# Block 0's first normalization on VectorE, two gaps later, and Q and K kept in DRAM in blocks of 1024 columns

### What is the reference?

```
p = x @ w_in                    # 1024 -> q | k | v | u | gate_b | gate_c, 512 columns each
attn = mixed_dilated_attention(q, k, v)   # 8 heads of 64; (window, dilation) = (128,1), (512,4), (2048,16)
                                          # o = sum_i o_i * softmax(lse)_i, ALiBi bias
conv = gate_b * conv3(gate_c * u)         # depthwise, width 3, centred
mix  = concat(rms(attn)*g_attn, rms(conv)*g_conv) @ w_o
x = LN1(alpha*x + mix)
x = LN2(alpha*x + (silu(x @ w_gate) * (x @ w_up)) @ w_down)   # 2816 wide
```

### Which lines change?

Block 0's tiles 0 and 1 get LN1 from VectorE as tiles 2 and 3 have it. `ap1` of tile tt is placed at gap 4*tt + 8 and not 4*tt + 6; cast and transpose follow it by two gaps for all four, which is two gaps later for tiles 2 and 3 and one gap earlier for tiles 0 and 1. The buffers x1g and x1h change places in the ring, and the wait ahead of tile 3 is on the last scores, not on the last store of the attention's result. The DRAM scratch of Q and K is laid out in blocks of 1024 columns, so that a row of a block is 2 KB and the rows of a block stand together; loads of Q (4 KB a row) and K (8 KB a row) are split into pieces of 2 KB, and a store of 512 columns writes 1 KB a row as before.

```diff
--- before.py
+++ after.py
@@ -24,7 +24,7 @@
 NB = NOWN // 512
 NX1, NX2 = 7, 3
 RATE, HOLD = 1.43, 30
-ON_DVE = ((0, 2), (0, 3))
+ON_DVE = ((0, 0), (0, 1), (0, 2), (0, 3))
 
 NKV = 18
 XSEQ = [(0, n) for n in range(2, 10)] + [(1, n) for n in (2, 3, 4, 5, 6, 7, 10, 11, 8, 9)] + [(0, n) for n in range(4, 10)]
@@ -483,9 +483,9 @@
                 n = 2 * tt + half
                 self.take("mix", 0, tt, half, pair=(n + 1) % 3)
                 self.lead += [(2 * n + 1, ("mix", 0, tt, half)), (2 * n + 2, ("mxe", 0, tt, half))]
-            at = 4 * tt + 6
+            at = 4 * tt + 8
             self.lead.append((at, ("ap1", 0, tt)))
-            self.lead += [(at + (2 if (0, tt) in ON_DVE else 5), (op, 0, tt)) for op in ("cast", "tr")]
+            self.lead += [(at + 2, (op, 0, tt)) for op in ("cast", "tr")]
         self.lead += [(5, ("xl2", 0, 3)), (18, ("al", 1))] + [(2 * k - 4, ("wdl", k)) for k in range(6, 11)]
         self.lead.sort(key=lambda it: it[0])
         for tb in range(NB):
@@ -596,8 +596,8 @@
     gcol_d = dt("gcol", [128, 8], F32, kind="ExternalInput").ap()
     lnp_d = dt("lnp", [128, 4 * D], F32, kind="ExternalInput").ap()
     yo = dt("yo", [NOWN, D], F32, kind="ExternalOutput").ap()
-    qs = dt("qs", [4, 128, NOWN], BF16, kind="Internal").ap()
-    ks = dt("ks", [4, 128, NOWN + 2 * HALO], BF16, kind="Internal").ap()
+    qs = dt("qs", [4, NOWN // 1024, 128, 1024], BF16, kind="Internal").ap()
+    ks = dt("ks", [4, NOWN // 1024 + 2, 128, 1024], BF16, kind="Internal").ap()
     vs = dt("vs", [2, 4, WIN, 192], BF16, kind="Internal").ap()
     ys = dt("ys", [4, 128, NOWN], BF16, kind="Internal").ap()
     ats = dt("ats", [4, 128, NOWN], BF16, kind="Internal").ap()
@@ -708,7 +708,7 @@
     x1h, = over(("a_At", "a_At"), row("x1h"))
     x1T, hT_hi = over(("a_PT", "a_PT"), ("x1T", [128, 8, 512], BF16), ("hThi", [128, 2, 512], BF16))
     x2 = [t[:] for t in (x2a, x2b, x2c)]
-    x1 = [t[:] for t in (x1a, x1c, x1d, x1h, x1e, x1f, x1g)]
+    x1 = [t[:] for t in (x1a, x1c, x1d, x1g, x1e, x1f, x1h)]
     x1b = lambda tb, tt: (x1bt if tb else x1bt0)[:, (4 * tb + tt) % 3]
     wr23, sg, ob = ([t[:, i] for i in range(2)] for t in (wr_t, sg_t, ob_t))
     hT = lambda f: hT_lo[:, f, :] if f < 20 else hT_hi[:, f - 20, :]
@@ -1086,10 +1086,10 @@
                     w.wait_ge(s_win[1], 16)
                     for s, use in P1.kq_need[ui, "q"].items():
                         w.wait_ge(s_st[s], 16 * use)
-                    e.dma_start(out=Qp[lp][:], in_=qs[hp, :, q0:q0 + HQ]).then_inc(s_q[lp], 16)
+                    e.dma_start(out=Qp[lp].rearrange("p (b n) -> p b n", n=1024), in_=qs[hp, q0 // 1024:(q0 + HQ) // 1024].rearrange("b p n -> p b n")).then_inc(s_q[lp], 16)
                     for s, use in P1.kq_need[ui, "k"].items():
                         w.wait_ge(s_st[s], 16 * use)
-                    e.dma_start(out=Kp[lp][:], in_=ks[hp, :, k0:k0 + 2 * HQ]).then_inc(s_k[lp], 16)
+                    e.dma_start(out=Kp[lp].rearrange("p (b n) -> p b n", n=1024), in_=ks[hp, k0 // 1024:(k0 + 2 * HQ) // 1024].rearrange("b p n -> p b n")).then_inc(s_k[lp], 16)
                 elif t[0] == "sty":
                     p = t[1]
                     kind, c, n, j, i, b = prods[p]
@@ -1188,7 +1188,7 @@
                     if tb:
                         w.wait_ge(s_a1n, k - 1)
                     elif tt == 3:
-                        w.wait_ge(s_ats, 16 * len(UNITS))
+                        w.wait_ge(s_S, NG)
                     w.wait_ge(s_mmx, 2 * kk - 1)
                     e.scalar_tensor_tensor(out=zb[:, hsl], in0=pp[u][:, 0, :], scalar=rs[tb % 2][:, 2 * tt:2 * tt + 1], in1=x2[xs][:, hsl], op0=ALU.mult, op1=ALU.add).then_inc(s_mxd, 1)
                     w.wait_ge(s_mmx, 2 * kk)
@@ -1582,9 +1582,9 @@
                     w.wait_ge(*ev_sem(p))
                     g0 = c * 4096 + (n - 2) * 512
                     if kind == "k":
-                        dst = ks[j, :, HALO + g0:HALO + g0 + 512]
+                        dst = ks[j, g0 // 1024 + 1, :, g0 % 1024:g0 % 1024 + 512]
                     else:
-                        dst = qs[j, :, g0:g0 + 512]
+                        dst = qs[j, g0 // 1024, :, g0 % 1024:g0 % 1024 + 512]
                     e.dma_start(out=dst, in_=st[s]).then_inc(s_st[s], 16)
                 elif t[0] == "stv":
                     p = t[1]
@@ -1609,7 +1609,7 @@
                     w.wait_ge(s_init, 1)
                     if t[1] == 0:
                         for hp in range(4):
-                            e.dma_start(out=ks[hp, :, 0:HALO], in_=z[:, 0:HALO]).then_inc(s_zero, 16)
+                            e.dma_start(out=ks[hp, 0], in_=z[:, 0:HALO]).then_inc(s_zero, 16)
                     else:
                         for hp in range(4):
                             e.dma_start(out=vs[0, hp, 0:HALO, :].rearrange("(p r) e -> p (r e)", r=8), in_=z[:, 0:8 * 192]).then_inc(s_zero, 16)
```

### Where does the old version spend its time?

One profiled execution on the slowest core, in us unless ns is written; L12 is line 12 of the kernel. 1 busy time (PEld: TensorE's weight loads), 2 busy tenths in 40 slices (PEclk: granted clock), 3 DMA queues, 4 the chain that ended last, 5 costly groups with the idle time before them and its releaser, 6 DMA issues.

```text
span 3199.9 us, 53607 instructions; the slowest of 8 cores (3167.7 to 3199.9 us)
## 1 busy us (share of the span) xinstructions
PE 3089.5 (97%) x18624; PEld 1499.0 (47%) x18624; DVE 1550.3 (48%) x2322; ACT 965.0 (30%) x1277; POOL 1146.8 (36%) x789
## 2 busy tenths in 40 slices
PE   7989899998998989999999999999999999999998
PEld 3435555554555434444444444444444444444443
DVE  2226678575777744334343443343434443434333
ACT  1117677775777511111111111111111111111110
POOL 1302233040365644343442543424424334244230
PEclk9999999999999999999999999999999999999999
DMA  9798788779689564543434435434353354343531
GB/s 191 128 211 210 168 193 177 191 169 214 151 199 213 163 172 119 184 145 109 168 122 152 142 99 178 145 109 167 118 163 135 106 172 144 116 161 112 171 109 70
DMA packets 364181, 493.27 MB, mean 154 GB/s; under 512 B 174224, under 2 KB 288912, under 8 KB 361488
## 3 DMA queue, kind: packets, MB, share of 16 engines
q1 hardware_dynamic: 228224, 355.81, 35.6%
q0 software_dynamic: 53088, 81.33, 13.8%
q10 hardware_dynamic: 82608, 52.71, 6.9%
HBM read 433.19 MB, written 99.61 MB: 167 GB/s over the span
## 4 chain that ended last, share of the span: by engine, by line
PE 85%; DMA 5%; SPq 2%; issue 2%; ACT 2%; DVE 2%; POOL 1%; ACTq 0%; DVEq 0%; POOLq 0%
PE ps L888 38%; PE ps L900 19%; PE ps L932 12%; PE ps L874 6%; PE ps L990 4%; PE ps L928 3%; PE ps L960 3%; DMA vs<-a_vst 2%; DMA a_win<-w_in 1%; DMA a_st<-w_o 1%; ACT a_PT L1105 1%; DMA a_Vt<-vs 1%; SPq L1599 0%; SPq L1651 0%; SPq L1648 0%
## 5 line engine op out<-in xcount | busy, mean ns | idle before, releaser
L932 PE MATMUL ps<-a_xT,a_win 128*128 128x512 bf16 x2624 | 615.2, 384 | 62.1 <-DVE a_hb L1316 20.6
L888 PE MATMUL ps<-c_x1T,a_win 128*128 128x512 bf16 x2816 | 625.5, 379 | 0.0
L888 PE MATMUL ps<-c_x1T,c_wr 128*128 128x512 bf16 x2784 | 619.0, 379 | 0.0
L1036 ACT ACTIVATE c_sg<-ps 128x512 f32<-128x512 f32 x352 | 210.4, 598 | 1255.5 <-PE ps L888 1255.5
L1232 DVE TENSOR_TENSOR c_hTlo<-ps,c_sg 128x512 bf16<-128x512 f32 x320 | 221.1, 691 | 736.0 <-PE ps L888 731.9
L888 PEld LDWEIGHTS ps<-c_x1T,a_win 128*128 128x128 bf16 x2816 | 274.9, 98 | 330.4
L1105 ACT ACTIVATE a_PT<-ps 128x1024 bf16<-128x1024 f32 x384 | 388.2, 1024 | 122.6 <-PE ps L960 115.1
L888 PEld LDWEIGHTS ps<-c_x1T,c_wr 128*128 128x128 bf16 x2784 | 271.8, 98 | 326.9
L932 PEld LDWEIGHTS ps<-a_xT,a_win 128*128 128x128 bf16 x2624 | 251.9, 98 | 350.7 <-issue 85.4
L1438 POOL TENSOR_TENSOR sc<-sc,mhalf 128x1 f32<-128x1 f32 x128 | 78.7, 615 | 838.9 <-DVE sc L1147 838.3
L1355 DVE TENSOR_TENSOR a_PT<-a_PT,a_et 128x1024 bf16<-128x1024 bf16 x384 | 316.1, 836 | 129.8 <-ACT a_PT L1105 127.5
(11 more groups left out here) (140 smaller groups left out, 2935.2 us busy)
## 6 DMA issues: line engine op xcount, KB each, us to landing
a_win<-wgu SPq DMA_DIRECT2D x176, 512.0 KB, 3.8
c_wr<-wgu SPq DMA_DIRECT2D x174, 512.0 KB, 3.8
a_Vt<-vs SPq DMA_DIRECT2D x196, 192.0 KB, 5.9
yo<-c_ob POOLq DMA_DIRECT2D x63, 512.0 KB, 3.3
a_xT<-xt POOLq DMA_DIRECT2D x23, 1026.0 KB, 16.6
vs<-a_vst SPq DMA_DIRECT2D x88, 192.0 KB, 6.4
a_Kp<-ks ACTq DMA_DIRECT2D x16, 1024.0 KB, 11.1
wgu<-w_gu POOLq DMA_DIRECT2D x22, 512.0 KB, 21.2
```

The source lines that it names most:

```text
L888: mm = e.matmul(pp[u][:, g, :], lhsT=wr[wr_slot(gi)][:, g, k, :], rhs=x1T[:, k, :], start=k == 0, stop=k == 7, skip_group_check=True)
L932: mm = e.matmul(bank(b)[:, 0:4 if i < 0 else 512], lhsT=win[:, cb, k, j * 128:(j + 1) * 128], rhs=rhs, start=k == 0, stop=k == 7, skip_gro ...
L1036: e.activation(out=sg[f % 2][:], in_=pp[u][:, 0, :], func=AF.Silu).then_inc(s_sg, 1)
```

### What were the times without the change?

| | |
|---|---|
| times of three runs | 3192.65, 3631.34, 3730.85 us (median 3631.34) |
| the profiled execution's own time | 3201.41 us |
| span of its slowest core (core 5) | 3199.9 us |
| spans of the 8 cores | 3167.7 to 3199.9 us |
| TensorE busy | 3089.5 us (97%) |
| VectorE, ScalarE, POOL busy | 1550.3, 965.0, 1146.8 us |
| DMA | 493.27 MB, mean 154 GB/s |
| packets under 512 B, under 2 KB, all | 174224, 288912, 364181 |
| K load, Q load (16 each), issue to landing | 11.1, 7.0 us |

### Did it help?

The edit hardly moved the run time (-0.18%).

The change made the kernel slightly faster: the ratio of its times to those of before is 0.9982, with a 95% interval of 0.9974 to 0.9991. On times near 3195 us that is 5.7 us, between 2.9 and 8.3. The median after is 3190.08 us and the lowest time is 3184.84 us. The prediction had 3177 us, 18 us down. In some executions the cores of a die run at a lower granted clock, whichever kernel it is (the highest times were 3730.85 and 3655.75 us); the comparisons here leave them out.

The account below looks back on a forecast made before the run. TensorE was taken as busy without a gap over most of the span, losing time in the handover and at stops behind full DMA engines; 3195 - 11 (handover) - 7 (layout) = 3177 us, range 3158 to 3196 us.

Parts of the forecast that it names:

- What bounds the handover: Between attention and block 0's gate/up products: TensorE idles 16.6 us behind VectorE's a_hb product; VectorE waits 5.5 us on POOL's tile-2 power.
- The gain of 11 us in the handover: Attention to block 0's gate products: four POOL operations, about 9.4 us, leave; VectorE pays 3.5 us; 11 us gained of 22.
- The lower clock: Handover: some TensorE matmuls run at the lower of two clocks after gaps, 427 against 213 ns spacing, estimated at 6 us.
- The load on VectorE: Handover: VectorE is busy some 42 us of the 72 us and becomes the next limit.
- The price of VectorE's row passes: Handover, tiles 0 and 1: two passes of 1.28 us replace one of 0.81 us, twice, 3.5 us in all.
- A late last transpose: End of handover: last transpose is issued two gaps later and may cost 2 to 3 us before line 888.
- The layout's 7 us: Q and K loads: 2 KB packets let V's 384-byte packets through sooner if engines alternate queues by packet; 7 us of 22.
- the prediction's stop of 12.4 us: K load of 8 KB rows meets full DMA engines: V queue's two issues take 14.2 us, TensorE stands 12.4 us.
- The one near 360 us: A stop like that of 12.4 us, placed near 355 us by the prediction, costing 7.3 us.

### Why was the prediction wrong?

The change has two parts. One moves LN1 of block 0's first two tiles to VectorE and applies LN1 two gaps later in the handover between attention and the gate products. The other keeps Q and K in DRAM in blocks of 1024 columns, so that they load in packets of 2 KB and no longer 4 and 8 KB. The prediction was 3177 us, 18 us faster: 11 us from the first part and 7 us from the second. Measured was a ratio of 0.9982 (0.9974 to 0.9991), 5.7 us. The main cause of the shortfall is the first part: it removed one stop of TensorE and lengthened the two beside it, so that the handover gained 2.0 us and not 11, and alone it gave 0.9999 (0.9987 to 1.0011). What was gained came mostly from the layout of Q and K, which alone gave 0.9988 (0.9979 to 0.9998), 3.8 us.

- **What bounds the handover** was read rightly. TensorE idles there behind VectorE's gate_c*u product, and VectorE behind POOL. The wait of VectorE for POOL's power of tile 2, with a stop of TensorE of some 8 to 9 us, was named as what the change removes, and it went: that stop was 2.2 us after.
- **The gain of 11 us in the handover is the step that failed.** It counted the removed stop and did not follow the inputs of the work that was moved. From the sum of squares to the first gate product it went from 61.1 to 59.1 us. VectorE now needs LN1's parameters at tile 0, and their load is issued only when a tile of x has left its buffer and lands 8 us later. The trace of before showed POOL waiting 2.3 us for that load; VectorE now waits 5.0 us, with the convolution behind it in its queue, and TensorE's first stop grew from about 2 us to 6.7 us. With tile 0's LN1 three gaps later the wait on the load was gone and the handover took 56.3 us; only half came back, as VectorE then had four row passes in one piece.
- **The last stop was not looked at.** It grew from 5.0 to 6.9 us; why it grew is open. What it hangs on is shown: POOL stood 7.2 us at tile 3's power with y and the next taps behind it. With the power moved behind that work as well, this stop was 2.5 us, the handover took 52.1 us (4.2 us less) and the kernel 0.9954 (0.9939 to 0.9969) of before. Together the two moves gave the handover 9.0 us against before: most of the time counted was there to be had, but this change did not take it.
- **The lower clock** was put at 6 us of the 22 that the handover loses. By the large matmuls that stood 427 ns apart and not 213, mean of the cores, the lower level cost 4.6 us before and 4.1 us after, at a mean granted clock of 0.867 and 0.881: almost nothing of it came back.
- **The load on VectorE** was put at 42 us of 72 beforehand; over 72 us of the slowest core, 1068 to 1140, the trace has 53.5 us. In the handover itself VectorE was busy 38.6 us before and 41.1 us after, and POOL 39.6 and 31.8 us. So 7.8 us went off POOL, where 9.4 were counted, and 2.5 us came onto VectorE, where 3.5 were.
- **The price of VectorE's row passes** was taken from an undisturbed one, 1.28 us. Beside POOL's work on tiles they took 1.5 to 3.25 us, and the trace of before already had one of 3.25 us, at tile 3. The Trainium skill states it on the page "SBUF — State Buffer", section "Who interferes with whom": a VectorE instruction with two SBUF inputs contends with a GpSimd instruction that reads SBUF. The traces agree: the same pass took 3.25 us with POOL's y and taps beside it and 1.29 us once POOL had done them.
- **A late last transpose** was forecast to cost 2 to 3 us before the gate products. No such wait shows after: TensorE goes into the first gate product without a gap on all eight cores.
- **The layout's 7 us** had the right direction, and was sized too high: 3.8 us alone, interval 0.6 to 6.7 us. The waits of TensorE on evictions into the buffers of V, Q and K, which wait for stores, were 22.7 and 24.3 us with long packets, 15.8 to 19.4 us in four kernels with 2 KB, and 15.5 us with 1 KB; the last gave 0.9974 (0.9964 to 0.9984), handover unchanged. Alongside, V's longest store went from about 27 us (long packets) to 24.3 to 25.9 us (2 KB) and 22.5 us (1 KB), while its median store stayed at 6.1 to 6.5 us and K's own stores landed no sooner. The Trainium skill, page "DMA: Bandwidth & Descriptors", section "Queues, rings and completion order", has each DMA engine go round the queues it has work for, a packet at a time. A packet is there a batch of descriptors, and no run here shows how K's rows fall into such batches. The runs agree in direction, for V's longest stores alone. That this is the mechanism is the best account, not isolated: splitting the loads with the old storage also put six issues in place of two on ScalarE's queue and made the kernel 1.2% slower. What was oversized is how much of the stops this frees. The stops between 730 and 800 us, where the prediction's stop of 12.4 us stood, took 6.3 us on average over the eight cores before, 2.2 to 4.1 us with 2 KB and 0.3 us with 1 KB. The one near 360 us went only from 6.2 to 3.9 us after the change. A third near 235 us hardly changed, 7.5 and 6.8 us: on the slowest core of before K's load had landed at about 220 us, and between 225 and 240 us the DMA engines were full in both kernels (busy share about 1 on the slowest cores), which points to other transfers.

### What carries over to other kernels?

When work moves from one in-order engine to another, list its inputs and ask when the last of them lands: a wait that cost nothing on the old engine stops everything queued on the new one. Take the price of an operation from a row where the other engines are as busy as they will be. A removed stop is worth its length only if the next one downstream does not depend on the same queue; follow the chain to its end. Where short transfers share the DMA engines with long ones, the packet size of the long ones is worth trying, and it has to be changed without more issues on a busy queue.

### What did the runs show of the hardware?

A pass of VectorE over 128x1024 f32 with two SBUF inputs took 1.28 us alone and up to 3.25 us with POOL at work on tiles beside it (tile 3, before and after; 1.29 us with POOL's work done first). With K's load split in four, an issue of a quarter took 0.6 us at the median and 3.3 us at most on the slowest core, and up to 4.1 us on another, where an issue of the whole had taken 0.5 us at the median; 64 of them in place of 16, and 32 for Q in place of 16, went with 38 us more of the kernel's time. Shorter packets made K's load a little longer (medians by core: mean 9.7 us with 8 KB, 10.7 with 2 KB in the layout alone, 11.6 with 1 KB) and were no worse for the kernel.
